# A streaming encoder layer on eight cores: squares spread behind the gates, five probability buffers, a reordered end of the mixers

### What is the reference?

```python
def layer_forward(x, mixer, norm_g, f1_g, f1_u, f1_d, w_in, ln_g, ln_b,
                  w_ba, w_bg, w_o, f2_g, f2_u, f2_d):
    x = x + 0.5 * rms_norm(swiglu(rms_norm(x, norm_g[0]), f1_g, f1_u, f1_d), norm_g[1])
    h = rms_norm(x, norm_g[2])
    q, k, v, u, gv, ga, gb = jnp.split(h @ w_in, SPLIT_POINTS, axis=-1)
    u = jax.nn.gelu(u, approximate=False)
    vn = layer_norm(jax.nn.gelu(gv, approximate=False), ln_g, ln_b)
    attn, gm, state = mixer(q, k, v, u, vn)      # window attention with sinks; spatial gate of u and vn
    merged = jax.nn.sigmoid(ga) * (attn @ w_ba) + jax.nn.sigmoid(gb) * (gm @ w_bg)
    x = x + rms_norm(merged @ w_o, norm_g[3])
    x = x + 0.5 * rms_norm(swiglu(rms_norm(x, norm_g[4]), f2_g, f2_u, f2_d), norm_g[5])
    return x, state
```

### Which lines change?

Square of next rows: ahead of a stage whose x tile is swapped in during F1, the four or five squares no longer stand together ahead of gate 18 but one by one behind the last silus (`late`), and the reciprocal root and the scaling stand behind the last product instead of ahead of the last gates. In F2 the squares of a swapped-in tile stand at step 6 and no longer at 9. Prompt mixers have 5 buffers for probabilities instead of 4, and P runs one step further behind S. At the end of the mixers the last P come before LN; in the sample's mixer the sample's BA and GT products move in among the prompt's, the sample's layer norm stands behind that of three prompt tiles, and its gain and bias are loaded late into probability buffers. The core of the diff:

```diff
         out.append(("S", i))
         if samp and i >= 5:
             out.append(("P", i - 5))
-        elif i % 2 and i >= 5:
-            out += [("P", i - 5), ("P", i - 4)]
+        elif not samp and i % 2 == 0 and i >= 6:
+            out += [("P", i - 6), ("P", i - 5)]
     if samp:
-        out += [("U", 0), ("P", n - 5), ("U", 1), ("GE", 0), ("P", n - 4), ("U", 2), ("P", n - 3), ("U", 3), ("LN", 0),
-                ("P", n - 2), ("U", 4), ("U", 5), ("P", n - 1), ("LN", 1), ("U", 6), ("U", 7), ("LN", 2)]
+        out += [("U", 0), ("P", n - 5), ("U", 1), ("GE", 0), ("P", n - 4), ("U", 2), ("P", n - 3), ("U", 3), ("P", n - 2),
+                ("U", 4), ("LN", 0), ("P", n - 1), ("U", 5), ("LN", 1), ("U", 6), ("U", 7), ("BA", 0), ("BA", 1), ("LN", 2),
+                ("BA", 2), ("BA", 3), ("BAS", 0), ("GT", 0), ("GT", 1), ("BA", 4), ("GT", 2), ("GT", 3), ("BA", 5), ("GTS", 0)]
     else:
-        out += [("U", 0), ("U", 1), ("GE", 0), ("U", 2), ("P", n - 4), ("P", n - 3), ("U", 3), ("U", 4), ("LN", 0), ("U", 5),
-                ("P", n - 2), ("P", n - 1), ("LN", 1), ("U", 6), ("U", 7), ("LN", 2)]
-    out += [("BA", 0), ("BA", 1), ("BA", 2), ("BA", 3), ("GT", 0), ("GT", 1), ("BA", 4), ("GT", 2), ("GT", 3), ("BA", 5),
-            ("GT", 4), ("GT", 5), ("BA", 6), ("GT", 6), ("GT", 7), ("BA", 7)]
-    return out + ([("GTS", 0)] if samp else [])
+        out += [("U", 0), ("P", n - 6), ("P", n - 5), ("U", 1), ("GE", 0), ("U", 2), ("P", n - 4), ("P", n - 3), ("U", 3),
+                ("U", 4), ("P", n - 2), ("P", n - 1), ("LN", 0), ("U", 5), ("LN", 1), ("U", 6), ("U", 7), ("LN", 2), ("BA", 0),
+                ("BA", 1), ("BA", 2), ("BA", 3), ("GT", 0), ("GT", 1), ("BA", 4), ("GT", 2), ("GT", 3), ("BA", 5)]
+    return out + [("GT", 4), ("GT", 5), ("BA", 6), ("GT", 6), ("GT", 7), ("BA", 7)]
 
 
 PLAN = {1: 5, 2: 5, 3: 5, 4: 5, 5: 5, 6: 4, 7: 4, 8: 4, 9: 4, 10: 4, 11: 4, 12: 5, 13: 4, 14: 4, 15: 4}
...
         junk = Pb[:, 0, :, :].rearrange("p a b -> p (a b)")
         PT = sb("PT", [128, NPB, 8, 128], BF16)
         obuf = sb("obuf", [128, 2, 16, 64], BF16)
-        lngS, lnbS = postD[0:32, 0:1024], postD[0:32, 1024:2048]
+        lngS = Pb[0:32, 1:3, :, :].rearrange("p a b c -> p (a b c)").bitcast(F32)
+        lnbS = PT[0:32, 0:2, :, :].rearrange("p a b c -> p (a b c)").bitcast(F32)
         stmp = sb("stmp", [128, 4, 512], F32)
         gvS_f = stmp[0:32, 0:2, :].rearrange("p a b -> p (a b)")
         gvS_o = postS = stmp[0:32, 2:4, :].rearrange("p a b -> p (a b)")
-        Pbx = stmp[:, 2, :].bitcast(BF16).rearrange("p (h n) -> p h n", h=4)
-        PTx = stmp[:, 3, :].bitcast(BF16).rearrange("p (c q) -> p c q", c=8)
+        Pbx = [stmp[:, b, :].bitcast(BF16).rearrange("p (h n) -> p h n", h=4) for b in (2, 0)]
+        PTx = [stmp[:, b, :].bitcast(BF16).rearrange("p (c q) -> p c q", c=8) for b in (3, 1)]
         sgt = sb("sgt", [128, 2, 512], F32)
         var = sb("var", [128, 10], F32)
         lnv, ssq = var[:, 0:5], var[:, 5:10]
...
             p = holder(k)
             return p is not None and SCHED[p].t != SCHED[k].t
 
+        def late(k):
+
+            return swapped(k) and SCHED[k - 1].ph == "F1"
+
         def carry_of(k):
             return max(i for i in range(k) if SCHED[i].ph == "M")
 
...
             return hTs[(k + 1) % 2][:, c, :]
 
         def npt(k):
-            return 3 if SCHED[k].samp else 4
+            return 3 if SCHED[k].samp else 5
 
         def pt_buf(k, i):
             s = i % npt(k)
-            return PT[:, s] if s < 3 else PTx
+            return PT[:, s] if s < 3 else PTx[s - 3]
 
         def p_buf(k, i):
             s = i % npt(k)
-            return Pb[:, s] if s < 3 else Pbx
+            return Pb[:, s] if s < 3 else Pbx[s - 3]
 
         def u_bank(c):
             return (6, 7, 2, 3)[c % 4]
...
                     if st.samp and u == 0:
                         w.wait_ge("ym", k, 0, "S")
 
+            def ba_sample(k, c):
+
+                fm_sample(k, piece(k, BA + c // 2), c % 2, ATS, 5, c * 32).then_inc(S["sx"], up("sx", k, "ba", c))
+
             def scores(k, i):
                 gr = group(k, i)
                 Q, g, s, lo = gr["Q"], gr["g"], gr["s"], gr["lo"]
...
                             w.wait_ge("norm", k, n - 1)
                         slot = piece(k, BA + c // 2)
                         fm_group(k, slot, c % 2, AT, ba_banks(k)[c % nb]).then_inc(S["ba"], up("ba", k, c))
+                        if st.samp and c >= 4:
+                            ba_sample(k, c)
+                    elif kind == "BAS":
+                        w.wait_ge("ugelu", k, "S")
+                        for cc in range(4):
+                            ba_sample(k, cc)
                     elif kind in FILLS:
                         base, name, done = FILLS[kind]
                         b = u_bank(c) if kind == "U" else 6 + nfill % 2
...
                                 w.wait_ge("sgS", k)
                             fm_sample(k, slot, c % 2, hTS, 5, (256 if kind == "GB" else 0) + c * 32).then_inc(
                                 S["sx"], up("sx", k, name, c))
-                if st.samp:
-                    w.wait_ge("gmS", k)
-                    for c in range(8):
-                        fm_sample(k, piece(k, BA + c // 2), c % 2, ATS, 5, c * 32).then_inc(S["sx"], up("sx", k, "ba", c))
                 for c in range(8):
                     slot = piece(k, BG + c // 2)
                     if c < 2:
...
                         ins = e.matmul(out=bank(k, 6 + c % 2), lhsT=ring[:, slot, kc * 256 + (c % 2) * 128:kc * 256 + (c % 2 + 1) * 128],
                                        rhs=gmT[:, kc, :], start=(kc == 0), stop=(kc == 7))
                     ins.then_inc(S["bg"], up("bg", k, c))
+                    if st.samp and c == 0:
+                        w.wait_ge("gmS", k)
                     if st.samp:
                         fm_sample(k, slot, c % 2, gmS, 5, 256 + c * 32).then_inc(S["sx"], up("sx", k, "bg", c))
                 for j in range(4):
...
                 st = SCHED[k]
                 more = k + 1 < len(SCHED)
                 for j in range(11):
-                    if more and j == (9 if swapped(k + 1) else 6):
+                    if more and not late(k + 1) and j == 6:
                         for n in range(SCHED[k + 1].n):
                             prenorm_sq(k + 1, n, junk)
-                    if more and j == (10 if swapped(k + 1) else 8):
+                    if more and not late(k + 1) and j == 8:
                         prenorm_scale(k + 1)
                     for fc in (2 * j, 2 * j + 1):
                         w.wait_ge("gate", k, fc)
...
                             w.wait_ge("act", k, fc - 2)
                         e.activation(out=sgt[:, fc % 2, :], in_=bank(k, (fc % 2) * 2), func=AF.Silu).then_inc(
                             S["silu"], up("silu", k, fc))
+                        if more and late(k + 1) and fc >= 22 - SCHED[k + 1].n:
+                            prenorm_sq(k + 1, fc - 22 + SCHED[k + 1].n, junk)
                         if st.samp and fc in (7, 15, 21):
                             bb, n = fc // 8, (BATCHES[fc // 8][1] - BATCHES[fc // 8][0]) * 32
                             w.wait_ge("sx", k, "u", fc)
...
                                 w.wait_ge("actS", k, bb - 1)
                             e.activation(out=sgS[:, 0:n], in_=bank(k, 4 + bb % 2)[:, 0:n], func=AF.Silu).then_inc(
                                 S["siluS"], up("siluS", k, bb))
+                if more and late(k + 1):
+                    prenorm_scale(k + 1)
                 post_sq(k)
 
             def exps(k, i):
...
                             e.tensor_tensor(out=actS[:, f0:f1, :], in0=bank(k, 4 + bb % 2)[:, 256:256 + n].rearrange("p (c t) -> p c t", t=32),
                                             in1=sgS[:, 0:n].rearrange("p (c t) -> p c t", t=32), op=ALU.mult).then_inc(
                                 S["actS"], up("actS", k, bb))
+                if more and late(k + 1):
+                    prenorm_rstd(k + 1)
                 if more:
                     prenorm_gain(k + 1)
                 post_gain(k)
...
                                 op0=ALU.add).then_inc(S["nw"], up("nw", ("ln", k), 0))
                 newton(("ln", k), rstd[:, :], 10)
                 w.wait_ge("nw", ("ln", k), 11)
+                for tt in range(3):
+                    e.tensor_scalar(out=vn[:, tt, :], in0=gvbuf[:, tt, :], scalar1=mv5[:, tt, 0:1], scalar2=rln[:, tt:tt + 1],
+                                    op0=ALU.subtract, op1=ALU.mult).then_inc(S["vn"], up("vn", k, tt))
                 if st.samp:
                     e.tensor_scalar(out=gvS_o, in0=gvS_f, scalar1=mv5[0:32, 4, 0:1], scalar2=rln[0:32, 4:5],
                                     op0=ALU.subtract, op1=ALU.mult).then_inc(S["vnS"], up("vnS", k, 0))
...
                         e.dma_start(out=gvs, in_=gvS_o).then_inc(S["gvo"], up("gvo", by=16))
```

(24 more changed lines are left out.)

### Where does the old version spend its time?

The page is one execution under the profiler, slowest core; times in us unless marked ns, Lnnn a source line. Parts: engine busy times, 40 slices in busy tenths (PEclk is TensorE's granted clock), DMA queues, the critical chain, the costliest instruction groups (busy, mean ns, idle before and its releaser), DMA issues.

```text
span 3180.7 us, 48195 instructions; the slowest of 8 cores (3133.5 to 3180.7 us)
## 1 busy us (share of the span) xinstructions
PE 2966.9 (93%) x16050; PEld 1356.2 (43%) x16050; DVE 1383.6 (44%) x2469; ACT 1002.5 (32%) x2014; POOL 389.1 (12%) x421
## 2 busy tenths in 40 slices
PE   3689999999999987998999999999999999999997
PEld 1334444444444443444444434444444544444443
DVE  1213323323322465777676767777332232332322
ACT  2212122122122361735345463644312212312211
POOL 1111000000000013132241313224000000000000
PEclk9899999999999998999999999999999999999998
DMA  9999789779778765989989798987665555575653
GB/s 174 205 212 244 196 215 226 196 214 225 197 207 220 206 154 115 258 177 234 224 190 249 183 258 184 231 203 180 181 220 163 194 168 193 200 223 166 215 184 113
DMA packets 523343, 635.74 MB, mean 200 GB/s; under 512 B 312752, under 2 KB 398368, under 8 KB 523104
## 3 DMA queue, kind: packets, MB, share of 16 engines
q1 hardware_dynamic: 414640, 549.17, 61.8%
q0 software_dynamic: 108464, 83.50, 17.2%
HBM read 552.95 MB, written 98.49 MB: 205 GB/s over the span
## 4 chain that ended last, share of the span: by engine, by line
PE 74%; DMA 8%; DVE 6%; SPq 5%; issue 3%; ACT 2%; POOL 2%; DVEq 0%; ACTq 0%; POOLq 0%
PE ps L539 43%; PE ps L598 19%; PE ps L847 4%; PE ps L812 3%; DMA xbuf<-xp 2%; DMA ring<-f1g 2%; PE ps L761 2%; SPq L1630 2%; ACT Pb L893 1%; SPq L1621 1%; DMA wsc<-ring 1%; POOL bufD L1440 1%; POOL bufABC L1445 1%; PE ps L687 1%; PE ps L658 1%
## 5 line engine op out<-in xcount | busy, mean ns | idle before, releaser
L539 PE MATMUL ps<-hT,ring 128*128 128x512 bf16 x7744 | 1734.1, 382 | 98.9 <-DVE hT L1094 45.2
L539 PEld LDWEIGHTS ps<-hT,ring 128*128 128x128 bf16 x7744 | 744.1, 98 | 992.8 <-issue 145.9
L598 PE MATMUL ps<-ring,bufABC 128*128 128x512 bf16 x2816 | 615.2, 380 | 0.0
L1183 DVE TENSOR_TENSOR bufABC<-ps,sgt 128x512 bf16<-128x512 f32 x352 | 241.9, 691 | 802.8 <-PE ps L539 749.2
L931 ACT ACTIVATE sgt<-ps 128x512 f32<-128x512 f32 x352 | 208.1, 595 | 899.2 <-PE ps L539 898.9
L598 PEld LDWEIGHTS ps<-ring,bufABC 128*128 128x128 bf16 x2816 | 273.8, 98 | 338.0 <-issue 12.0
L914 ACT ACTIVATE Pb<-ps 128x512 bf16<-128x512 f32 (+1 forms) x198 | 118.2, 597 | 826.8 <-PE ps L598 571.9
L1214 DVE TENSOR_TENSOR ps<-ps,biasT 128x1024 f32<-128x1024 f32 (+2 forms) x136 | 161.3, 1186 | 96.6 <-PE ps L658 91.8
L1111 DVE TENSOR_TENSOR bufD<-ps,gb 128x512 f32<-128x512 f32 x64 | 44.3, 691 | 350.7 <-ACT Pb L914 349.2
L955 ACT ACTIVATE Pb<-ps,negm 128x256 bf16<-128x256 f32 (+2 forms) x432 | 164.5, 469 | 10.4 <-DVE negm L1219 10.3
L1216 DVE TENSOR_REDUCE smax<-ps 128x4 f32<-128x1024 f32 (+2 forms) x136 | 160.6, 1181 | 14.1
(11 more groups left out here) (176 smaller groups left out, 1934.1 us busy)
## 6 DMA issues: line engine op xcount, KB each, us to landing
ring<-wsc SPq DMA_DIRECT2D x759, 512.0 KB, 4.7
xsc<-xbuf SPq DMA_DIRECT2D x56, 512.0 KB, 9.8
wsc<-ring SPq DMA_DIRECT2D x33, 512.0 KB, 8.4
xbuf<-xsc SPq DMA_DIRECT2D x32, 512.0 KB, 7.4
yp<-xbuf POOLq DMA_DIRECT2D x32, 512.0 KB, 6.6
xbuf<-xp SPq DMA_DIRECT2D x28, 512.0 KB, 11.0
xbuf<-xsc POOLq DMA_DIRECT2D x6, 2048.0 KB, 12.7
wsc<-win POOLq DMA_DIRECT2D x17, 512.0 KB, 14.4
```

The lines of the kernel that those rows point to most:

```text
L539: ins = e.matmul(out=bank(k, b), lhsT=ring[:, slot, kc * 256 + lc * 128:kc * 256 + (lc + 1) * 128], rhs=rhs[:, kc, :], start=(kc == 0), st ...
L598: ins = e.matmul(out=bank(k, b)[0:rows(u), :], lhsT=lhsT, rhs=ring[:, sd, at + i * 512:at + (i + 1) * 512], start=(fc == 0), stop=(fc == 21))
L1183: e.tensor_tensor(out=act[:, fc, :], in0=bank(k, (fc % 2) * 2 + 1), in1=sgt[:, fc % 2, :], op=ALU.mult).then_inc(S["act"], up("act", k, fc))
```

### What were the times without the change?

| what | value |
|---|---|
| two timed executions | 3186.13 us and 3509.45 us (median 3347.79 us) |
| the profiled execution's own time | 3182.25 us |
| span of its slowest core (core 2) | 3180.7 us |
| spans of the 8 cores | 3133.5 to 3180.7 us |
| busy PE (matmul) | 2966.9 us, 93% of the span |
| busy DVE, ACT, POOL | 1383.6, 1002.5, 389.1 us |
| DMA traffic | 635.74 MB, mean 200 GB/s |

### What was expected?

TensorE was taken to bound the kernel, busy for 93% of the span, so only its idle time could be won. The terms 22 - 3 + 17 + 9 = 45 us took 3186 us to 3141 us, range 3115 to 3180 us.

### What happened to the run time?

The kernel now needs 0.79% less time.

The changed kernel takes 0.9921 of the time of the kernel before (95% interval 0.9909 to 0.9934), that is 25 us less. The median of all its executions is 3163.56 us, that of before 3187.3 us. Among both kernels' executions some are 5 to 14% longer than the rest; the ratio leaves them out. The profiled execution has a span of 3152.7 us on its slowest core, 4, where before it was core 2 with 3180.7 us; by median of the 8 cores the span went from 3170.0 to 3145.6 us.

What follows compares the result with a forecast made beforehand.

Steps and rivals of the forecast that it cites:

- The squares: F1 stages: one square of about 1.3 us behind each silu fits the 3.45 us between gates; 22 us won.
- The later transposes: Down part after F1: four transposes start some 8 us later on the sync queue, weight loads behind; 3 us of new waits.
- The strongest way to a slower kernel: Down part: transposes' queue time grows to 16 us, sixth piece some 10 us late in six stages; 60 us lost, 3198 us.
- The prompt mixers: Seven prompt mixers: one more step of lag and a fifth buffer cover most waits for transposed probabilities; 17 us won.
- The sample's mixer: Sample's mixer: BA 0 and 1 ahead of the sample's layer norm on DVE remove most of an 11.3 us wait; 9 us.
- The F2 squares: F2 stages: squares at step 6 change nothing, as their tile is there long before.
- the likeliest case: Whole kernel: 3141 us, from 45 us won; a time within 2% of before was given 0.81.

### Why was the prediction right in its time and wrong in some of its terms?

**The squares: right, and somewhat undersized.** The forecast was that one square of about 1.3 us fits behind each silu, and that this wins 22 us, less 3 us of new waits from later transposes. It won 27.1 us: the six F1 stages between down products went from 710.9 to 683.8 us by median of the cores, 114.0 us each, which is what the undisturbed F2 stage takes. This is the main cause of the measured gain. With this part alone in the kernel before, the ratio was 0.987 (0.9817 to 0.9923), with it and all the rest 0.9921 (0.9909 to 0.9934): the rest added nothing that these ratios show. A part of the larger size, 5.1 us at most, is the clock: in these stages the old kernel had 10.2 us at the lower granted clock (0.5) by median of the cores, the new one none.

**The later transposes: right that they move, and the 3 us of waits all but failed to come.** They were expected 8 us later; in the stage looked at they start 6.0 us after the first down product, 6.7 us later than before. They occupied the sync queue for 5.63 us, the weight loads resumed 11.7 us into the down part, and the sixth down piece is due at about 17 us (an estimate: 5 pieces of 3.45 us). Over all F1 stages and cores of the changed kernel they held the queue for at most 7.8 us, and the waits for weights in the down part sum to at most 0.4 us on a core. The margin is thin: such waits stand 17.6 to 19.1 us into the down part, as the step said, and with the layer-norm order put back one core had 2.4 us of them, the longest 1.7 us. The strongest way to a slower kernel, transposes that hold the queue for 16 us, was not seen in any F1 stage.

**The prompt mixers: wrong, and in sign.** The step read: one more step of lag and a fifth buffer cover most of the 27.1 us of waits for transposed probabilities, 17 us won. The seven mixers took 6.3 us more (959.3 to 965.6 us by median of the cores, whose ranges overlap; the last of them took 135.7 instead of 132.3 us, apart on all cores). Two things failed in it. First, the diff also moves the first layer-norm statistics on DVE behind the last P pair, and the prediction gave that no price. In the last mixer DVE then idles 1.83 and 2.54 us for P products and starts the statistics 11.6 us after the last scores, not 8.6 us; the normalised rows come later, TensorE waits for them in GT, and the matmuls behind the wait run at half clock. The number that shows it: with the statistics (and one product, U 5, beside them) put back in the changed kernel, the mixers took 951.1 instead of 965.6 us, 14.5 us less, and with only the statistics moved in the old kernel they took 990.0 instead of 959.3 us. Second, lag and buffers were mis-sized: under the old order they won 7.6 us by median, not 17 us, against mixers wholly as before (951.1 against 958.7 us, with ranges of the cores that overlap). Half of the waits stayed (13.0 of 27.1 us in the changed kernel, 16.7 us with the order put back), and a wait for transposed attention rows stands behind the ones that went: 15.2 us on the slowest core with the order put back, 10.6 us before.

**The sample's mixer: right in kind, 5.1 us instead of 9 us.** The wait of 11.3 us behind the sample's layer norm fell to 3.3 us, and that for the sample's gate, 3.3 us, went. New waits in GT took 3.9 us for DVE's rows and 1.4 us for GpSimd's. The step named one part of this change, BA 0 and 1 ahead of the sample's layer norm; no run takes its parts singly, so which of them won the 5.1 us is not shown.

**The F2 squares: wrong, and small.** They were said to change nothing, as the tile is there long before step 6. On some cores it isn't: on core 7 the last of the four writes of the old tile (8.95 us) and the load of the new one behind it (16.06 us) ended together only at 2596.8 us of the run, and ACT sat idle for 4.18 us before its first square, with the silus behind it. Over seven stages that cost 1.7 us by median and 6.2 us on core 7; with the squares back at step 9 all cores took 820.0 or 820.2 us.

In sum -27.1 - 5.1 + 6.3 + 1.7 = -24.2 us where -45 us were forecast. The time fell inside the range because the range was wide enough for one lost term, and because the larger gain of the squares made up for a part of it: the likeliest case was 20 us off. That is luck more than a right sum.

The half clock is seen in the changed kernel's last mixer. TensorE was busy for 0.96 us of 4 us while it waited for the rows; the granted clock then was 0.50, 1.2 of 2.4 GHz, and eight matmuls took 3.62 us instead of 1.89 us. Over the seven mixers the stretches at 0.5 sum to 22.2 us by median of the cores before, 39.3 us after, 18.8 us with the order put back.

The Trainium skill, in "TensorE: Matmul & The Clock Gate", section "Wait — 56ns, not 53.3ns?", gives the start-to-start time of back-to-back matmuls at the low clock as columns over 1.2 GHz, for 512 columns 426.7 ns. The trace agrees: the weight loads of the eight matmuls start at 2159.70, 2160.12, 2160.55 us and so on, 0.43 us apart.

### What carries over to other kernels?

When a wait is covered, look at what the same edit does to the order of every other engine: a window list that one engine reads for its own overlap is also DVE's program, and work of which TensorE needs the result (here a statistics chain of some 14 us) must start as soon as its inputs are there, ahead of work whose input isn't. A block of off-path work between two links of a chain, here four squares between two silus, is best cut into pieces that each fit into a gap, and put behind the link, once its data surely have landed. A trace of every core with stage times side by side tells gains and losses apart that cancel in the total.

### What did the runs show of the hardware?

In the last mixer of the changed kernel four short waits of 0.46 to 1.31 us, with three matmuls of 128 columns between them, were followed by the half clock, though no single wait was long: the eight matmuls behind them lost 1.7 us (3.62 against 1.89 us) beyond the waits' own 4.0 us. In the kernel before, two waits of 1.20 and 1.11 us at the same place, with 32 large matmuls between them, left the granted clock at 1.00. So here a short wait next to a dense stretch cost its own length, and a cluster of them cost the speed of what followed too.
